# Holding back the expert gathers behind the last weight tile, and turning peer_v's rows by 64 partitions

### What is the reference?

```python
def peer(h, w_query, sub_keys, expert_u, expert_v):
    q = jnp.einsum('btd,dq->btq', h, w_query).reshape(b_, t_, PEER_HEADS, 2, PEER_HALF)
    s = jnp.einsum('bthpc,pkc->bthpk', q, sub_keys).astype(jnp.float32)
    s1, i1 = lax.top_k(s[..., 0, :], PEER_TOPK)
    s2, i2 = lax.top_k(s[..., 1, :], PEER_TOPK)
    ...
    top_s, pos = lax.top_k(cand, PEER_TOPK)
    ids = jnp.take_along_axis(cand_id, pos, axis=-1)
    g = jax.nn.softmax(top_s, axis=-1).astype(h.dtype)
    ...
    def one(args):
        hx, e, ge = args
        a = gelu(jnp.einsum('nd,nkd->nk', hx, expert_u[e])) * ge
        return jnp.einsum('nk,nkd->nd', a, expert_v[e])
```

### What was edited?

1. POOL issues the first gather as before, and ahead of the second it waits until the last weight tile has landed.
2. In `GATHERS` and `USES`, three more `peer_v` items stand ahead of the 17th of `peer_u` (the first whose rows belong to unit 1). At the tail, nine `peer_v` items are left after the last of `peer_u`, where there were twelve.
3. A `peer_v` row lands 64 partitions away from where its `peer_u` row does: `rows_across` is a copy of `rows_once` with its halves exchanged, and the dot products and the lane numbers are exchanged to match.

```diff
--- before.py
+++ after.py
@@ -84,15 +84,21 @@
 PARTS = 3
 BATCH = 8
 SKIP = 2.0 * EXPERTS
-U_ALONE = 12
+U_ALONE, V_MORE = 12, 3
 GATHERS = [("u", _i) for _i in range(U_ALONE)]
-for _i in range(ITEMS - U_ALONE):
+for _i in range(HALF - U_ALONE):
     GATHERS += [("v", _i), ("u", U_ALONE + _i)]
-GATHERS += [("v", _i) for _i in range(ITEMS - U_ALONE, ITEMS)]
+GATHERS += [("v", HALF - U_ALONE + _i) for _i in range(V_MORE)]
+for _i in range(HALF):
+    GATHERS += [("v", HALF - U_ALONE + V_MORE + _i), ("u", HALF + _i)]
+GATHERS += [("v", _i) for _i in range(ITEMS - U_ALONE + V_MORE, ITEMS)]
 USES = [("u", _i) for _i in range(U_ALONE)]
-for _i in range(ITEMS - U_ALONE):
+for _i in range(HALF - U_ALONE):
     USES += [("u", U_ALONE + _i), ("v", _i)]
-USES += [("v", _i) for _i in range(ITEMS - U_ALONE, ITEMS)]
+USES += [("v", HALF - U_ALONE + _i) for _i in range(V_MORE)]
+for _i in range(HALF):
+    USES += [("u", HALF + _i), ("v", HALF - U_ALONE + V_MORE + _i)]
+USES += [("v", _i) for _i in range(ITEMS - U_ALONE + V_MORE, ITEMS)]
 WHOLE_ITEMS = 6
 IDS_STEP = 3
 HOME_STEPS = (10, 11)
@@ -263,6 +269,7 @@
         rows_once = sb("rows_once", H + 2 * K + 128, [P, ITEMS], U32)
         found = sb("found", H + 2 * K + 256, [P, HALF], U32)
         found_f = sb("found_f", H + 2 * K + 320, [P, HALF])
+        rows_across = sb("rows_across", H + 2 * K + 832, [P, ITEMS], U32)
         found_back = sb("found_back", H + 2 * K + 960, [P, HALF])
         home = sb("home", H + 2 * K + 384, [P, HALF])
         home_u = sb("home_u", H + 2 * K + 448, [P, 3, HALF], U32)
@@ -810,10 +817,10 @@
                         bring_home(HOME_STEPS.index(i))
                 else:
                     add_experts(i)
-                    if i == ITEMS - U_ALONE:
+                    if i == ITEMS - U_ALONE + V_MORE:
                         take_dots(ITEMS - 1)
                         sum_dots(ITEMS - 2, ITEMS - 1)
-                    if i == ITEMS - U_ALONE + 1:
+                    if i == ITEMS - U_ALONE + V_MORE + 1:
                         sum_dots(ITEMS - 1, ITEMS)
 
         @block.scalar
@@ -1017,7 +1024,8 @@
                 act.wait_ge(dotted, i + 1)
                 if i >= DOT_BUFS:
                     act.wait_ge(dots_summed, i - DOT_BUFS + 1)
-                act.copy(dots[i % DOT_BUFS][:], bank[:, DOT_BANK, 0:P]).then_inc(dots_out, 1)
+                across = dots[i % DOT_BUFS][:].rearrange("p (h r) -> p h r", h=2)[:, ::-1]
+                act.copy(across, bank[:, DOT_BANK, 0:P].rearrange("p (h r) -> p h r", h=2)).then_inc(dots_out, 1)
 
             def activate(first, end):
 
@@ -1290,7 +1298,7 @@
             dve.scalar_tensor_tensor(out=hn[:], in0=x2[:], scalar=rs_ffn[:], in1=bank[:, 0], op0=ALU.mult, op1=ALU.mult)\
                .then_inc(hn_ready, 1)
 
-            dve.wait_ge(lanes_set, 2)
+            dve.wait_ge(lanes_set, 3)
             link(dve.scalar_tensor_tensor(out=name_of[:], in0=eye[0:2 * TOPK, 0:TOPK], scalar=float(KEYS),
                                           in1=eye[0:2 * TOPK, TOPK:2 * TOPK], op0=ALU.mult, op1=ALU.add))
 
@@ -1379,8 +1387,13 @@
                 link(dve.tensor_scalar(home[:], home[:], float(PICKS), None, ALU.add))
                 dve.tensor_copy(home_u[:, 0], home[:])
                 link(dve.tensor_tensor(dup[:], home[:], place[:, HALF * u:HALF * (u + 1)], ALU.not_equal))
-                dve.scalar_tensor_tensor(out=rows_once[:, HALF * u:HALF * (u + 1)], in0=dup[:], scalar=SKIP,
-                                         in1=row_id[:, u], op0=ALU.mult, op1=ALU.add).then_inc(once_ready, 1)
+                mine = slice(HALF * u, HALF * (u + 1))
+                link(dve.scalar_tensor_tensor(out=rows_once[:, mine], in0=dup[:], scalar=SKIP, in1=row_id[:, u],
+                                              op0=ALU.mult, op1=ALU.add))
+                for h in range(2):
+                    ins = dve.tensor_copy(rows_across[P // 2 * h:P // 2 * (h + 1), mine],
+                                          rows_once[P // 2 * (1 - h):P // 2 * (2 - h), mine])
+                ins.then_inc(once_ready, 1)
                 at = home_u[:, 0]
                 dve.tensor_scalar(home_u[:, 1], at, P - 1, None, ALU.bitwise_and)
                 link(dve.tensor_scalar(home_u[:, 2], at, 7, None, ALU.logical_shift_right))
@@ -1394,7 +1407,7 @@
 
                 if u == 1:
                     dve.wait_ge(spread_ready, 1)
-                dve.tensor_tensor(at_item[:], along(lane[:, 0:ITEMS], HALF, ITEMS), over(home_at[:, u, 1], HALF, ITEMS),
+                dve.tensor_tensor(at_item[:], along(lane[:, P // 2:P // 2 + ITEMS], HALF, ITEMS), over(home_at[:, u, 1], HALF, ITEMS),
                                   ALU.is_equal)
                 shares = [share[:, :, part].rearrange("p m a -> p a m") for part in range(PARTS)]
                 link(dve.tensor_copy(shares[0], weights[:, u]))
@@ -1463,8 +1476,9 @@
                 pool.tensor_tensor(rest, whole, hi_half(k)[:].bitcast(F32), ALU.subtract).then_inc(w_split_pool, 1)
 
             pool.wait_ge(valued, 1)
-            pool.iota(lane[:], [[1, P]], base=0, channel_multiplier=0, allow_small_or_imprecise_dtypes=True)\
-                .then_inc(lanes_set, 1)
+            for h in range(2):
+                pool.iota(lane[:, P // 2 * h:P // 2 * (h + 1)], [[1, P // 2]], base=P // 2 * (1 - h), channel_multiplier=0,
+                          allow_small_or_imprecise_dtypes=True).then_inc(lanes_set, 1)
             pool.iota(place[:], [[P, ITEMS]], base=0, channel_multiplier=1, allow_small_or_imprecise_dtypes=True)\
                 .then_inc(lanes_set, 1)
 
@@ -1487,13 +1501,16 @@
                         pool.wait_ge(rows_turned, 4 * (bi + 1))
                     else:
                         pool.wait_ge(v_used, bi + 1)
+                if n == 1:
+                    pool.wait_ge(tile_in[(N_TILES - 1) % RING], 16 * ((N_TILES - 1) // RING + 1))
                 if kind == "u" and i < WHOLE_ITEMS:
                     pool.indirect_dma_start(slot[SLOT_OF[n]][:], None, peer_u,
                                             bass.IndirectOffsetOnAxis(ap=rows_of[:, i:i + 1], axis=0))\
                         .then_inc(rows_in[SLOT_OF[n]], 16)
                 else:
                     pool.indirect_dma_start(slot[SLOT_OF[n]][:], None, peer_u if kind == "u" else peer_v,
-                                            bass.IndirectOffsetOnAxis(ap=rows_once[:, i:i + 1], axis=0),
+                                            bass.IndirectOffsetOnAxis(ap=(rows_once if kind == "u" else rows_across)[:, i:i + 1],
+                                                                      axis=0),
                                             bounds_check=EXPERTS - 1, oob_is_err=False)\
                         .then_inc(rows_in[SLOT_OF[n]], 16)
```

### What did one profiled run look like?

How to read it: one execution, slowest core, us unless ns; L and a number is a source line. 1 busy time by engine, 2 the same in 40 slices (tenths; PEclk the granted TensorE clock), 3 DMA queues, 4 the chain that set the end, 5 groups by cost and what they waited for, 6 DMA issues and landing times.

```text
span 438.9 us, 8593 instructions; the slowest of 8 cores (431.9 to 438.9 us)
## 1 busy us (share of the span) xinstructions
PE 352.6 (80%) x3692; PEld 246.3 (56%) x3692; DVE 179.9 (41%) x359; ACT 176.8 (40%) x327; POOL 96.2 (22%) x92
## 2 busy tenths in 40 slices
PE   0386979999995999985657567489989999999945
PEld 0364767778874768440313136378767677777511
DVE  3972244449669687320103639909920000000000
ACT  2731152137527795200102044288536564655300
POOL 2200000008800000000000325412924453544000
PEclk9999789999999899987585657599989999999988
DMA  8999999999999999999999999999999999999981
GB/s 192 318 349 342 345 341 340 299 334 334 344 335 338 352 346 312 340 348 340 349 342 343 346 301 343 336 337 319 340 334 342 328 341 338 322 343 327 340 331 74
DMA packets 21747, 142.95 MB, mean 326 GB/s; under 512 B 3646, under 2 KB 3903, under 8 KB 4840
## 3 DMA queue, kind: packets, MB, share of 16 engines
q1 hardware_dynamic: 11996, 83.27, 56.3%
q0 software_dynamic: 9216, 58.52, 39.4%
q10 hardware_dynamic: 498, 0.63, 0.5%
HBM read 150.72 MB, written 0.28 MB: 344 GB/s over the span
## 4 chain that ended last, share of the span: by engine, by line
PE 46%; DMA 40%; DVE 5%; issue 4%; ACT 2%; SPq 2%; POOL 0%; POOLq 0%; ACTq 0%; DVEq 0%
DMA ring<-in_tiles 34%; PE bank L743 14%; PE bank L434 8%; DMA slot<-in_peer_v,rows_once 7%; PE bank L753 7%; PE bank L789 5%; PE bank L766 2%; PE bank L420 2%; PE bank L448 2%; PE bank L421 2%; PE bank L424 2%; DVE ring_lo L1087 1%; SPq L389 1%; DVE probs L1180 1%; PE bank L776 1%
## 5 line engine op out<-in xcount | busy, mean ns | idle before, releaser
L743 PE MATMUL bank<-consts,slot 128*128 128x128 f32 x512 | 67.7, 286 | 9.0 <-issue 8.5
L1012 ACT COPY rowsT<-bank 128x512 f32<-128x512 f32 x128 | 66.4, 604 | 20.2 <-PE bank L743 19.9
L743 PEld LDWEIGHTS bank<-consts,slot 128*128 128x128 f32 x512 | 59.5, 147 | 26.7 <-issue 25.9
L420 PE MATMUL bank<-h_hi,w_hi 128*128 128x256 f32 x128 | 39.7, 310 | 27.7 <-DVE ring_lo L1087 27.7
L1495 POOL DMA_INDIRECT slot<-in_peer_v,rows_once x32 | 36.2, 1131 | 65.4 <-PE bank L743 47.6
L420 PEld LDWEIGHTS bank<-h_hi,w_hi 128*128 128x128 f32 x128 | 27.0, 211 | 33.8 <-DVE ring_lo L1087 19.5
L789 PE MATMUL bank<-slot,own_weight 128*32 128x512 f32 x256 | 37.8, 669 | 8.2 <-DMA slot<-in_peer_v,rows_once 8.1
L838 ACT CAST w_hi<-ring 128x1024 fp32r<-128x1024 f32 x24 | 24.4, 1046 | 48.3 <-DMA ring<-in_tiles 44.8
L1433 DVE TENSOR_TENSOR own_weight<-own_weight,acted 128x32 f32<-128x32 f32 x32 | 6.0, 213 | 83.3 <-ACT acted L1025 83.3
L448 PE MATMUL bank<-ring,hnT 128*32 128x256 f32 x256 | 26.6, 571 | 15.6 <-DMA ring<-in_tiles 14.9
L421 PE MATMUL bank<-h_lo,w_hi 128*128 128x256 f32 x128 | 38.6, 302 | 0.0
(11 more groups left out here) (291 smaller groups left out, 512.5 us busy)
## 6 DMA issues: line engine op xcount, KB each, us to landing
ring<-in_tiles SPq DMA_DIRECT2D x76, 1024.0 KB, 28.3
xT<-in_xT SPq DMA_DIRECT2D x4, 512.0 KB, 8.2
small<-in_small SPq DMA_DIRECT2D x1, 922.0 KB, 25.8
bias<-bias_rows ACTq DMA_DIRECT2D x4, 128.0 KB, 9.9
slot<-in_peer_v,rows_once POOLq DMA_INDIRECT x32
slot<-in_peer_u,rows_once POOLq DMA_INDIRECT x26
out<-y_rows SPq DMA_DIRECT2D x1, 256.0 KB, 2.1
consts<-in_const SPq DMA_DIRECT2D x1, 193.0 KB, 15.3
```

The lines of the kernel that those rows point to most:

```text
L420: pe.matmul(dst, hi[:, at], h_hi[:, c], start=(c == 0), stop=False)
L743: mm = pe.transpose(bank[:, b, P * (c % 4):P * (c % 4 + 1)], slot[SLOT_OF[n]][:, P * c:P * (c + 1)], eye)
L1012: act.copy(rowsT[i % 2][:, 4 * b:4 * (b + 1)].rearrange("p c r -> p (c r)"), bank[:, b])\
```

### How long did it take before?

| | us |
|---|---|
| time, median of 3 runs | 440.9 (440.74 to 441.5) |
| the profiled execution, own time | 440.76 |
| its span, slowest core (core 3) | 438.9 |
| spans of the 8 cores | 431.9 to 438.9 |
| TensorE matmul busy | 352.6 (80%) |
| VectorE busy | 179.9 (41%) |
| ScalarE busy | 176.8 (40%) |
| POOL busy | 96.2 (22%) |

### What happened to the run time?

Slower: a run takes 1.1% more time than it did.

The kernel got slower: 445.35 us median (444.8 to 448.19, 9 runs) against 440.95 us for the kernel before, timed beside it. The ratio is 1.0108, with a 95% interval of 1.0086 to 1.013. The forecast was 439.4 us, with a range up to 443.3 us.

A forecast was written before the change was run, and what follows sets the result against it. The prediction took the DMA engines to bound the kernel. Its terms, 2 - 0.5 - 3 = -1.5 us against the 440.95 us of the kernel before, gave 439.4 us, with a range of 434.5 to 443.3 us.

The forecast's parts named there:

- What bounds the kernel: Around the change and at the end: the DMA engines, 0.97 to 0.99 busy, set the time, so idle engine time is lost.
- The weight tile: The last weight tile, with one gather ahead of it: lands near 257.5 us, 2 us earlier, off the bound.
- The size of the gap: Between first and second gather: all 16 DMA engines empty for about 2 us, 0.94 us of it issue on POOL; +2 us.
- The turn: At the tail: peer_v rows landing 64 partitions away mix the engines' excesses; -3 us, half of 5.9 us.
- The low rate while both queues run: While weight tiles and first gathers share the engines: the rate of 287 GB/s may improve; -0.5 us.
- The three peer_v items moved ahead: Ahead of unit 1's first peer_u item: 0 us, since POOL's next free slots wait for unit 1's rows in either order.
- The slower case: At tail and gap: engines slow by themselves, nothing from turning rows, gap 2 to 2.5 us; 443.2 us; chance of slower 0.28.

### Why was the prediction wrong?

**The main cause.** The changed kernel is 1.08% slower (445.35 against 440.95 us) because GpSimd's wait for the last weight tile lets the queue of gathers run dry, which costs the mean of the 16 DMA engines about 5.5 us of work, in a kernel whose end is set by the DMA engines. With this wait alone added to the old kernel the time rose by 1.51%; with it alone taken out of the changed kernel the time was 0.19% below the old one. The time that the mean engine isn't busy between 246 and 274 us went from 0.4 to 5.9 us with the wait, in the mean of the cores, and back to 0.36 us without it. With the same wait placed behind two more gathers it was 1.05 us, and the time was that of the old kernel (ratio 1.0005), though the fourth to sixth gathers were issued nearly as late as with the early wait: the empty queue costs, not GpSimd's waiting.

**What bounds the kernel: right.** The prediction held that the DMA engines bound the end and that idle engine time is lost. The lost engine time (+5.5 us) and the gain at the tail (-1.6 us) add up to 3.9 us, and the last gather landed 3.7 us later. The weight tile was forecast to land 2 us earlier, to no gain. It landed 1.4 us earlier in the mean, and the sum of the two other terms leaves no gain for it.

**The size of the gap: the step that failed.** The gap in the work of the DMA engines was put at 2 us: the issue of one gather (0.94 us) and as much again until the first bytes. It is 5.5 us. The forecast left out two terms, the engines' uneven finish ahead of the landing and the time from the landing to the next issue, and its last one was too small on half of the cores. These are stretches of core 7 of the changed kernel, with busy time by engine, clock, DMA share and GB/s:

```profile
252.00:254.00 2.00, 2.00 (x24) 1.08 (x21) 0.00 (x0) 2.00 (x3) 0.00 (x0) 0.50 0.95 328
254.00:256.00 2.00, 0.61 (x8) 0.00 (x0) 0.82 (x2) 1.15 (x2) 0.00 (x0) 0.50 0.54 213
256.00:258.00 2.00, 0.36 (x4) 0.20 (x8) 2.00 (x3) 0.00 (x0) 0.00 (x0) 0.50 0.12 49
258.00:260.00 2.00, 1.57 (x16) 0.38 (x8) 1.97 (x3) 0.36 (x1) 1.35 (x2) 0.50 0.00 0
260.00:262.00 2.00, 1.47 (x5) 1.07 (x6) 1.79 (x9) 0.39 (x2) 1.46 (x2) 0.50 0.34 70
262.00:264.00 2.00, 1.54 (x8) 1.24 (x7) 1.82 (x11) 0.37 (x1) 1.73 (x2) 0.50 1.02 385
```

First, the 16 engines don't finish together. A tile has landed only when the last of them is done with it (257.3 us here), while the share was 0.54 from 254 us and 0.12 from 256 us. The prediction took the engines as one. It knew of uneven ends at the tail, and didn't use that here, where the wait makes a second tail in the middle of the kernel. This part costs 1.8 us of the mean engine on this core, and 2.0 us in the mean of the cores (1.5 to 3.1).

Second, from the last tile's last packet to the first packet of the next gather 3.85 us passed (257.28 to 261.13 us) with every engine empty: 0.3 us until GpSimd's wait ends, 0.8 us until the gather's instruction starts at 258.38 us, 0.94 us for it, and 1.8 us more until the first packet. The first two legs, 1.1 us on every core, weren't in the forecast at all. The last leg comes in two sizes: 0.7 us on cores 0, 3, 4 and 6, and 1.8 to 2.0 us on the other four, so the whole empty stretch is 2.7 to 2.8 us or 3.9 to 4.0 us, 3.35 us in the mean. In the old kernel with the wait alone this leg is 0.7 us on five cores and 1.7 to 1.9 us on three. What decides between the two is open. On core 3 the instruction ended at 258.97 us and packets move from 259.64 us, as these stretches of it show; on core 7 it ended at 259.32 us, and the share above is 0.34 from 260 to 262 us only because packets move from 261.13 us.

```profile
258.00:259.00 1.00, 1.00 (x12) 0.20 (x4) 1.00 (x3) 0.00 (x0) 0.95 (x1) 0.50 0.00 0
259.00:260.00 1.00, 0.44 (x5) 0.23 (x2) 1.00 (x1) 0.37 (x1) 0.77 (x1) 0.50 0.77 123
260.00:261.00 1.00, 0.54 (x3) 0.14 (x2) 0.96 (x3) 0.37 (x1) 0.73 (x2) 0.50 0.56 213
```

Third, some 0.4 us goes before all engines are full again. The three parts add up to 5.8 us, beside the 5.9 us between 246 and 274 us. By core the whole loss is 4.7 us on cores 0, 4 and 6, and 6.3 to 6.8 us on the other five.

The Trainium skill bears on the last leg: "DMA: Bandwidth & Descriptors", section "Latency and other measured facts", gives about 1 us to the first byte of a transfer that GpSimd issues, and a memory latency of up to 2 us at high load. Counted from the start of GpSimd's instruction, the first packet came after 1.6 to 1.7 us on four cores and after 2.8 to 2.9 us on the other four, both above the first figure; whether memory latency makes the difference isn't shown.

**The turn: the right way, too large in size.** The prediction was that one engine gets the excess of rows twice when both tables skip the same partitions, and that landing the `peer_v` rows 64 partitions away mixes the excesses and takes 3 us off. No trace tells which engine ends last, so the reason stays argued; the size is measured. With the turn alone the kernel was 0.22% faster (441.97 against 442.55 us on one chip; interval of the ratio 0.9959 to 0.9997), that is 1 us, with the excess of the last landing over the mean engine's end down from 6.3 to 5.05 us. The 3 us were half of an excess of 5.9 us, all of it taken to come from skips. With every row fetched in the old kernel, so that all partitions move the same bytes, 3.4 us of excess stayed (one run, on another chip). Half of the other 2.9 us is 1.45 us, an estimate close to the 1.2 to 1.7 us that the excess shrank by in the four kernels with the turn. Why the engines end unevenly with equal bytes is open. The Trainium skill says that two of the 16 engines are usually slower ("DMA: Bandwidth & Descriptors", section "Latency and other measured facts"); no run here tells one engine from another.

**The low rate while both queues run: no gain.** The prediction gave 0.5 us back for the 287 GB/s of the old kernel around 255 us, blaming the two queues at once. In the changed kernel, core 3 moves only 283 GB/s from 265 to 270 us at a share of 0.99, with gathers alone, so a low rate doesn't need the two queues at once; what makes it is open:

```profile
265.00:270.00 5.00, 2.85 (x19) 2.31 (x17) 2.04 (x11) 0.79 (x2) 3.92 (x5) 0.84 0.99 283
```

**The three peer_v items moved ahead: right.** They were forecast at 0. The kernels with the turn, with and without them, stood at 0.9981 and 0.9978 of the old one. They do change what the waits show: on core 7 TensorE waits 17.6 us for peer_u items with the new order, and it does so in the kernel that is faster than the old one as well as in the slower one. With the old order it waits 2.2 us (old kernel) and 8.8 us (with the turn).

**The forecast as a whole.** With the terms as measured the sum is +5.5 for the gap and -1 to -1.6 for the turn, some +4 us or more, against the +4.4 us of the medians; the forecast had 2 - 0.5 - 3. Most of the miss, 3.5 us, is the gap; the turn makes 1.4 to 2 us of it and the low rate 0.5 us. The slower case had been given 443.2 us, with the gap at "2 to 2.5 us", so the same mis-sized term also set the upper end of the range too low.

### What carries over to other kernels?

Where the DMA engines set the end, count what stands in their queues at each moment: a wait that lets the queue run dry costs the uneven finish of the engines plus the whole way from landing through semaphore and issue to the first packet (here 1.8 + 3.85 us on one core, 2.0 + 3.35 us in the mean), even if the wait gives another transfer the engines to itself. The same wait with two more 1 MB gathers issued ahead of it cost about a fifth as much (ratio 1.0005 beside 0.9981 without it, two figures whose intervals overlap, where the early wait stands at 1.0108). Before counting on a better balance of engines, measure how uneven they are with equal bytes, since no more than the rest is likely to be had.

### What did the runs show of the hardware?

With every gather fetching all its rows, 1 MB over 128 partitions each time, the last gather still landed 3.4 us after the mean engine was done (2.8 to 4.0 us over the cores). And a gather issued onto idle DMA engines moved its first packet 0.7 us after GpSimd's instruction had ended on some cores and 1.7 to 2.0 us after it on others (on nine and on seven of the 16 cores traced in the two kernels that wait ahead of the second gather; on core 7 of the changed kernel from 259.32 to 261.13 us). In the old kernel, with the weight tiles still queued, the first gathers left no such gap: the time in which the mean engine wasn't busy was 0.4 us there.
